# Six places for gathered rows in the sample's second expert pass, and 16 row additions moved into it

**Profiler page.** The page is one execution under the profiler, slowest core; times in us unless marked ns, Lnnn a source line. Parts: engine busy times, 40 slices in busy tenths (PEclk is TensorE's granted clock), DMA queues, the critical chain, the costliest instruction groups (busy, mean ns, idle before and its releaser), DMA issues.

```text
span 3269.2 us, 40556 instructions
## 1 busy us (share of the span) xinstructions
PE 3169.1 (97%) x14740; PEld 2626.7 (80%) x14740; DVE 1967.5 (60%) x3375; ACT 1043.2 (32%) x1435; POOL 1859.3 (57%) x1430
## 2 busy tenths in 40 slices
PE   7999899999999999999999999999999999999998
PEld 6777787888888888777888888888887788878886
DVE  3511316994100001755559997888885788888888
ACT  2632223333322222500113333445453233323332
POOL 3044345655544443374677663666666788788851
PEclk9999899999999999999999999999999999999999
DMA  6278678777777777398899998999999999999995
GB/s 242 90 254 270 228 244 316 244 240 238 242 242 244 242 248 269 120 370 300 291 353 348 321 317 301 396 401 398 404 398 402 388 363 358 355 353 365 360 370 183
DMA packets 323258, 986.28 MB, mean 302 GB/s; under 512 B 47616, under 2 KB 82944, under 8 KB 311680
## 3 DMA queue, kind: packets, MB, share of 16 engines
q1 hardware_dynamic: 227664, 706.70, 61.9%
q0 software_dynamic: 91264, 272.96, 22.3%
q10 hardware_dynamic: 4144, 4.19, 0.4%
HBM read 735.19 MB, written 248.51 MB: 301 GB/s over the span
## 4 chain that ended last, share of the span: by engine, by line
PE 56%; POOL 19%; issue 17%; DMA 4%; DVE 2%; DVEq 1%; SPq 0%; ACT 0%; POOLq 0%; ACTq 0%
PE ps L1327 17%; PE ps L1329 17%; PE ps L1328 17%; POOL v_row L896 6%; POOL value L879 5%; POOL w_lo L845 4%; POOL u_lo L845 4%; PE ps L1625 3%; DMA v_row<-in_v_rows,row_i 2%; DMA u_lo<-lo_dram 1%; DMA act_in<-act_dram 1%; DMA pair<-pair_dram 1%; PE ps L1501 0%; PE ps L1543 0%; DVE acc L990 0%
## 5 line engine op out<-in xcount | busy, mean ns | idle before, releaser
L1327 PE MATMUL ps<-xt_hi,w_hi 128*128 128x512 f32 (+1 forms) x2424 | 948.7, 391 | 16.8 <-POOL w_lo L845 6.9
L896 POOL DMA_INDIRECT v_row<-in_v_rows,row_i x512 | 679.3, 1327 | 461.0 <-DVE acc L990 348.5
L1328 PE MATMUL ps<-xt_lo,w_hi 128*128 128x512 f32 (+1 forms) x2424 | 938.7, 387 | 0.0
L990 DVE SCALAR_TENSOR_TENSOR acc<-v_row,share,acc 128x1024 f32<-128x1024 f32 x512 | 658.1, 1285 | 264.2 <-DMA v_row<-in_v_rows,row_i 229.8
L1329 PE MATMUL ps<-xt_hi,u_lo 128*128 128x512 f32 x2048 | 798.0, 390 | 0.0
L879 POOL DMA_INDIRECT value<-act_dram,value_i x512 | 634.0, 1238 | 202.3 <-issue 153.6
L845 POOL TENSOR_TENSOR u_lo<-u_raw,w_hi 128x512 fp32r<-128x512 f32 x256 | 360.3, 1429 | 339.7 <-ACT w_hi L721 330.7
L1327 PEld LDWEIGHTS ps<-xt_hi,w_hi 128*128 128x128 f32 x2424 | 457.2, 189 | 114.4 <-POOL w_lo L845 12.1
L1328 PEld LDWEIGHTS ps<-xt_lo,w_hi 128*128 128x128 f32 x2424 | 457.2, 189 | 89.2 <-issue 0.2
L1329 PEld LDWEIGHTS ps<-xt_hi,u_lo 128*128 128x128 f32 x2048 | 384.7, 188 | 79.9
L743 ACT ACTIVATE act_t<-ps 128x512 f32<-128x512 f32 x256 | 153.0, 598 | 862.6 <-PE ps L1329 862.6
(11 more groups left out here) (226 smaller groups left out, 3988.2 us busy)
## 6 DMA issues: line engine op xcount, KB each, us to landing
u_raw<-in_u_t SPq DMA_DIRECT2D x256, 512.0 KB
pair<-pair_dram SPq DMA_DIRECT2D x69, 1024.0 KB, 7.5
lo_dram<-u_lo SPq DMA_DIRECT2D x128, 512.0 KB, 5.3
act_dram<-act_t SPq DMA_DIRECT2D x256, 256.0 KB, 4.6
u_lo<-lo_dram SPq DMA_DIRECT2D x128, 512.0 KB, 5.6
u_raw<-in_v_rows SPq DMA_DIRECT2D x128, 512.0 KB, 6.9
w_raw<-in_weights SPq DMA_DIRECT2D x69, 512.0 KB, 5.2
pair_dram<-w_hi SPq DMA_DIRECT2D x69, 512.0 KB, 5.7
```

Source lines behind the costliest of these rows:

```text
L896: pool.indirect_dma_start(out=v_row[:, i % ROWS_DEEP, :], out_offset=None, in_=v_rows, in_offset=bass.IndirectOffsetOnAxis(ap=row_i[:, tt, ...
L990: dve.scalar_tensor_tensor(out=there, in0=v_row[:, i % ROWS_DEEP, :], scalar=share[:, tt, k:k + 1], in1=there, op0=ALU.mult, op1=ALU.add). ...
L1327: pe.matmul(where, lh, rh, start=first, stop=False)
L1328: pe.matmul(where, lh, rl, start=False, stop=False)
```

**Timings so far.**

| what | value |
|---|---|
| median of 3 runs | 3275.38 us (3274.37 to 3278.0) |
| the profiled execution: its time / its span | 3271.01 us / 3269.2 us |
| PE busy | 3169.1 us (97%) |
| DVE busy | 1967.5 us (60%) |
| ACT busy | 1043.2 us (32%) |
| POOL busy | 1859.3 us (57%) |
| row gathers on POOL (L896) | 512 of 1327 ns |
| value gathers on POOL (L879) | 512 of 1238 ns |
| row additions on DVE (L990) | 512 of 1285 ns |

**Reference program.**

```python
def peer(x, w_q, keys, u, v):          # 16384 experts, 8 heads, the top 16 of each head: 128 rows a token
    ...
    ue = u[eidx]
    act = gelu(einsum('cd,chkd->chk', xc, ue), approximate=False)
    ve = v[eidx]
    return einsum('chk,chkd->cd', gate * act, ve)
```

**Change tried.**

`ROWS_GATES`, the count of rows added before the second pass, goes from 292 to 276. In the second pass the places for rows are six: the four of before, and two in `late_row`, which lies over `xt_lo` and is used once TensorE has done the last tile of the first pass.

```diff
-ROWS_DEEP = 4
+ROWS_DEEP, LATE_DEEP = 4, 6
-BATCH_ROWS, LAST_ROWS = 2, 18
+BATCH_ROWS, LAST_ROWS = 2, 2
...
+def row_slot(i):
+    return i % ROWS_DEEP if i < ROWS_GATES else (i - ROWS_GATES) % LATE_DEEP
+
+def rows_of_slot(i):
+    return [m for m in range(i) if row_slot(m) == row_slot(i)]
...
+        late_row = at("late_row", 34, [P, LATE_DEEP - ROWS_DEEP, D])
...
+        def row_home(i):
+            slot = row_slot(i)
+            return v_row[:, slot, :] if slot < ROWS_DEEP else late_row[:, slot - ROWS_DEEP, :]
...
-                    if i >= ROWS_DEEP:
-                        pool.wait_ge(row_taken, i - ROWS_DEEP + 1)
+                    users = rows_of_slot(i)
+                    if users:
+                        pool.wait_ge(row_taken, users[-1] + 1)
+                    elif i >= ROWS_GATES:
+                        pool.wait_ge(w_used, made(2 * STREAM - 1))
...
-                    pool.indirect_dma_start(out=v_row[:, i % ROWS_DEEP, :], ...).then_inc(row_in[i % ROWS_DEEP], 16)
+                    pool.indirect_dma_start(out=row_home(i), ...).then_inc(row_in[row_slot(i)], 16)
...
-                    dve.wait_ge(row_in[i % ROWS_DEEP], 16 * (i // ROWS_DEEP + 1))
+                    dve.wait_ge(row_in[row_slot(i)], 16 * (len(rows_of_slot(i)) + 1))
                     dve.drain()
-                    dve.scalar_tensor_tensor(out=there, in0=v_row[:, i % ROWS_DEEP, :], ...)
+                    dve.scalar_tensor_tensor(out=there, in0=row_home(i), ...)
```

More of the change, by code:

```diff
@@ L327, in encoder @@
         value_in = [sem(f"value_in{h}") for h in range(PEER_HEADS)]
-        row_in, row_taken = [sem(f"row_in{k}") for k in range(ROWS_DEEP)], sem("row_taken")
+        row_in, row_taken = [sem(f"row_in{k}") for k in range(LATE_DEEP)], sem("row_taken")
         hot_made = sem("hot_made")
@@ L895, in fetch_rows @@
                         fetch_acc(tt + 1)
-                    pool.indirect_dma_start(out=v_row[:, i % ROWS_DEEP, :], out_offset=None, in_=v_rows,
-                                            in_offset=bass.IndirectOffsetOnAxis(ap=row_i[:, tt, k:k + 1], axis=0)).then_inc(row_in[i % ROWS_DEEP], 16)
+                    pool.indirect_dma_start(out=row_home(i), out_offset=None, in_=v_rows,
+                                            in_offset=bass.IndirectOffsetOnAxis(ap=row_i[:, tt, k:k + 1], axis=0)).then_inc(row_in[row_slot(i)], 16)
                     for _ in range(values_beside(i)):
@@ L987, in add_rows @@
                         normalised(4, tt - 1, acc[:, (tt - 1) % 2, :])
-                    dve.wait_ge(row_in[i % ROWS_DEEP], 16 * (i // ROWS_DEEP + 1))
+                    dve.wait_ge(row_in[row_slot(i)], 16 * (len(rows_of_slot(i)) + 1))
                     dve.drain()
-                    dve.scalar_tensor_tensor(out=there, in0=v_row[:, i % ROWS_DEEP, :], scalar=share[:, tt, k:k + 1], in1=there,
+                    dve.scalar_tensor_tensor(out=there, in0=row_home(i), scalar=share[:, tt, k:k + 1], in1=there,
                                              op0=ALU.mult, op1=ALU.add).then_inc(row_taken, 1)
```

**Predicted.** GpSimd's requests were taken to bound the second pass while values are gathered: 362 requests at 1.69 us from a start at 2535 us put tile 107 about 14 us later. Forecast 3289 us, 8 times in 10 between 3268 and 3304 us.

**Effect.** Run time stayed within half a per cent, up by 0.34%.

| | before | changed |
|---|---|---|
| median | 3275.52 us (3274.37 to 3282.42, 7 runs) | 3287.76 us (3282.79 to 3290.1, 7 runs) |
| ratio to before | | 1.0034, 95% interval 1.0022 to 1.0046 |
| the profiled execution: time / span | 3271.01 / 3269.2 us | 3282.79 / 3281.0 us |
| TensorE's first and last matmul of the second pass | 2543.1 and 3257.8 us: 714.8 us | 2532.5 and 3269.6 us: 737.1 us |

The changed kernel is slower by 0.22 to 0.46%. Its second pass begins 10.6 us earlier and takes 22.3 us longer: 11.7 us, which is the difference of the two spans (11.8 us).

What follows compares the result with a forecast made beforehand.

Steps and rivals of the forecast that it cites:

- That GpSimd is full: Second pass, 2600 to 3110 us: GpSimd sends 298 requests, 1.69 us each, waiting only 6.6 us for a free place.
- The sum of requests: Second pass, row 280 to row 481: 201 rows at 1.8 requests are 362, times 1.69 us is 612 us.
- The earlier start: Start of the second pass: 6 us earlier, 2535 instead of 2541 us, as 16 rows of 512 KB leave that stretch.
- The longer pass: Second pass: tile 107 starts at about 3157 instead of 3143 us, last 21 tiles unchanged, so about 14 us lost.
- That more places take no request away: Second pass: more places remove none of GpSimd's request time and can save at most 6.6 us of waits.
- That GpSimd would stand still while the first pass ends: End of the first pass: GpSimd fills four free places, then stands still; the other two wait for TensorE's last tile.
- The way in which the time could have ended on the other side: Second pass: requests of 1.6 us, or TensorE unhindered from an earlier start: about 3260 us; faster by over 0.2%: 0.17.

**Why the prediction was right.**

The main cause: in the second pass GpSimd, not TensorE, sets the pace, because it has to send a request for each row and one for most rows' values as well. A request takes 1.67 us there (305 in 510 us, with no wait for a free place), so the changed kernel's 236 / 122 = 1.93 rows a tile, at 1.8 requests a row, need 5.8 us a tile; TensorE's own 24 matmuls need 5.5 us. Measured between tiles 26 and 105: 5.82 us a tile, where it was 5.62 us. The runs that show it: with the changed kernel's requests sent in another order (30 values in a gap of 41 us in which GpSimd stood still, fewer beside each later row), all rows where the change put them, the kernel took 3250.9 us instead of 3287.8 us, at 5.53 us a tile; and with the kernel before left as it was but for values held back into the second pass, a tile took 5.83 us and the kernel 3298.8 us instead of 3276.5 us, of which a part is a pass that began 7.9 us later.

- That GpSimd is full, though the page gives it 57% of the span, and TensorE 97%: right. Before the change GpSimd's part of a tile, 220 / 122 = 1.80 rows at 1.8 requests of 1.69 us, was 5.5 us, as long as TensorE's, which is why TensorE could be 98% busy and look like the bound. The step was to divide: 510 us less the 6.6 us of waiting, over 298 requests, 1.69 us; measured after the change, 1.67 us.
- The sum of requests, 362 from the start of the pass to row 481, the first row behind the last value, 612 us: row 481's request went out 604.1 us after the first request for a new place (3137.95 - 2533.83 us), 8 us less. It was forecast for 3147 us, so it came 9 us early. From there to the addition 5 us were allowed, and it took 10.7 us: VectorE began row 481 at 3148.66 us, forecast 3152 us. Two misses in part made up for each other. TensorE began tile 107 at 3154.3 us, forecast 3157 us, and the last 21 tiles took as long as before, as forecast.
- The earlier start, since 16 rows of 512 KB leave a stretch with full DMA queues: forecast 6 us, measured 10.6 us. This term was too small. Of TensorE's 10.5 us of idle time between 2500 and 2600 us 2.0 us are left; gone are the wait of 6.2 us for `a_lo` and those of 3.3 us for `u_lo` coming back from DRAM, and the granted clock of the stretch went from 0.95 to 1.00, the upper of its two levels. The reason given for it is only in part shown. The DMA share of the stretch hardly moved (1.03 to 1.01), but weight tiles no longer came late: between 2500 and 2545 us ScalarE had waited 20.3 us for them, now not at all. And VectorE, which works in program order, came to the first `ga` at 2525.1 instead of 2540.5 us, since it had no 16 rows to wait for and add first. No run separates the two.
- The longer pass: forecast 14 + 6 = 20 us, measured 22.3 us. With the start too small by 4.6 us and the pass by 2.3 us, the sum came out within 2 us: 14 us forecast, 11.8 us between the profiled executions, 12.2 us between the medians. The mechanism was right; that the sum is this close is partly luck.
- That more places take no request away, and are worth at most the waits for a place, 6.6 us: with the places alone the kernel took 3269.9 us beside 3276.5 us. With the rows moved and four places kept it took 3286.5 us. The gain lies in the size forecast as a bound; in the profile of that run nothing shows where it arises, so that the waits for a place are its cause is not shown.
- That GpSimd would stand still while the first pass ends: right, 41.0 us in one wait. That is also why the move is dear: the requests beside 16 rows were taken from a stretch that had room and put where there was none.
- The way in which the time could have ended on the other side, requests of 1.6 us or a TensorE that runs unhindered from an earlier start: neither came, since a request took 1.67 us, and TensorE waited 27.7 us for `a_lo`. With the requests in the other order it runs almost unhindered: it then waits 4.6 us in the whole pass, and the pass takes 704.6 us.
- VectorE and the DMA queues were not named as bounds, though both look full. With half the bytes of each row (DMA share 0.80 to 0.86 instead of 0.98 to 1.00) the kernel took 3281.2 us, 6 us less in the medians, and its pass 3 us less. With the requests in the other order VectorE did the same additions and was busier (89% instead of 84%) in the faster kernel. But VectorE has a part in the price of a request, as the last section shows.

**What to carry to other kernels.**

Moving work to relieve one stretch has to be priced in the requests of the engine that issues the transfers, at the rate of the stage that receives them; the engine's share of the whole span says nothing of it. Where the instructions and their issue gaps fill a window and almost no wait for another engine is left, that engine has no room for more, and a buffer more gives about the waits that are left; whether it is the bound is told by its time for a tile beside that of the other engines (here 5.8 beside 5.5 us). Before buying buffers, look at how requests of two kinds are interleaved: here the order of the values alone was worth 37 us.

**What the runs showed of the hardware.**

What an indirect DMA request costs GpSimd depends on what VectorE is doing when it starts. With VectorE idle it takes 0.94 us and the next comes 0.30 us later (28 requests in the 34 us from 2492 us of the kernel whose requests go out in another order, with the DMA share at 1.02). In the second pass, with VectorE 84 to 89% busy, the means of the groups lie between 1.33 and 1.42 us in the changed kernel, in that one and in the one with half the bytes, and single requests take up to 1.99 us. It is not the fullness of the DMA queues: at a share of 0.82 in place of 0.99 the mean stayed between 1.33 and 1.40 us.

The trace shows what it is. In these lines of the changed kernel (VectorE first, then GpSimd) the first three requests start while an instruction of VectorE runs, at 3135.55, 3137.47 and 3139.28 us, and they end 0.80, 0.82 and 0.81 us after it ends (the first at 3135.90 + 1.74 = 3137.64 us, the addition at 3135.55 + 1.29 = 3136.84 us). The fourth starts while VectorE is idle and takes 0.94 us, although an addition starts before it ends.

```profile
3135.55 1.29 DVE L1009 SCALAR_TENSOR_TENSOR acc<-v_row,share,acc 128x1024 f32<-128x1024 f32 x1 [1.42 <-DMA v_row<-in_v_rows,row_i]
3137.47 1.28 DVE L1009 SCALAR_TENSOR_TENSOR acc<-late_row,share,acc 128x1024 f32<-128x1024 f32 x1 [0.64 <-DMA late_row<-in_v_rows,row_i]
...
3139.28 1.22 DVE L1318 TENSOR_TENSOR u_lo<-u_raw,w_hi 128x1024 fp32r<-128x1024 f32 x1
3140.41 0.69 DVE L1320 TENSOR_TENSOR a_lo<-ga,a_hi 128x512 fp32r<-128x512 f32 x1
3141.97 1.28 DVE L1009 SCALAR_TENSOR_TENSOR acc<-late_row,share,acc 128x1024 f32<-128x1024 f32 x1 [0.88 <-DMA late_row<-in_v_rows,row_i]
```

```profile
3135.90 1.74 POOL L915 DMA_INDIRECT v_row<-in_v_rows,row_i  x1 [0.30 <-issue]
3137.95 1.62 POOL L915 DMA_INDIRECT v_row<-in_v_rows,row_i  x1 [0.30 <-issue]
3139.88 1.43 POOL L915 DMA_INDIRECT v_row<-in_v_rows,row_i  x1 [0.30 <-issue]
3141.61 0.94 POOL L915 DMA_INDIRECT v_row<-in_v_rows,row_i  x1 [0.30 <-issue]
```

It holds throughout: between 2600 and 3110 us of the seven profiled kernels all 258 requests that start while no `TENSOR_TENSOR` or `SCALAR_TENSOR_TENSOR` of VectorE runs take 0.93 to 0.96 us, and of the 1846 that start during one 1778 end 0.80 to 0.84 us after that instruction does. So a request waits for the VectorE instruction in progress and then takes its 0.8 us; its bytes don't matter. VectorE's additions last 1.29 us in the mean of the changed kernel, whether a request is running when they start or not.

The Trainium skill, "SBUF — State Buffer", section "Who interferes with whom", says that a VectorE instruction with two SBUF inputs contends with a GpSimd instruction that reads SBUF, and section "SBUF: two separate sides" that whichever starts first holds the shared ports for its whole instruction; VectorE's instructions of this stage read two SBUF tiles, and each request reads its indices from SBUF. The times above agree with it. The first of these sections also infers that `tensor_tensor` does not hold up the writing of DMA descriptors; the gathers here wait behind `TENSOR_TENSOR` all the same, and the measurement decides. That the shared ports are the reason is a reading and is not shown.
